# Fifth weight tile split inside each stage's opening, a third place for shifted copies, and a gate product in four column groups

**Profile.** One profiled execution on the slowest core, in us unless ns is written; L12 is line 12 of the kernel. 1 busy time (PEld: TensorE's weight loads), 2 busy tenths in 40 slices (PEclk: granted clock), 3 DMA queues, 4 the chain that ended last, 5 costly groups with the idle time before them and its releaser, 6 DMA issues.

```text
span 3261.7 us, 63178 instructions
## 1 busy us (share of the span) xinstructions
PE 3090.0 (95%) x26619; PEld 2839.4 (87%) x26619; DVE 1327.6 (41%) x1960; ACT 1047.3 (32%) x1535; POOL 201.0 (6%) x290
## 2 busy tenths in 40 slices
PE   7999999999999999899999997899999999999998
PEld 6888999999976666599999983789999888899998
DVE  3545544324450111254442444454432454644422
ACT  2433222222265444442222321532222343322222
POOL 1002000014000000020000200010000100200001
PEclk9999999999979999999999999999999999999999
DMA  3233323323204999922333234222332223423331
GB/s 103 71 97 104 91 85 91 98 63 89 80 29 185 356 389 388 358 78 78 90 91 98 72 88 107 62 71 86 90 100 83 65 64 98 123 77 90 94 95 46
DMA packets 479759, 377.08 MB, mean 116 GB/s; under 512 B 27945, under 2 KB 440030, under 8 KB 479612
## 3 DMA queue, kind: packets, MB, share of 16 engines
q1 hardware_dynamic: 466544, 358.22, 34.7%
q10 hardware_dynamic: 11020, 16.22, 1.4%
q0 software_dynamic: 2048, 0.53, 0.2%
HBM read 348.81 MB, written 17.26 MB: 112 GB/s over the span
## 4 chain that ended last, share of the span: by engine, by line
PE 88%; ACT 4%; DVE 3%; SPq 1%; issue 1%; POOL 1%; ACTq 0%; DMA 0%; POOLq 0%; DVEq 0%
PE acc L923 63%; PE acc L993 4%; PE acc L1488 3%; PE acc L1457 2%; PE acc L1529 2%; PE acc L957 2%; PE acc L1004 1%; SPq L748 1%; ACT mix L2865 1%; PE acc L1051 1%; PE acc L1368 1%; PE acc L1649 1%; DVE wsp L1742 1%; PE acc L1472 1%; PE acc L1420 1%
## 5 line engine op out<-in xcount | busy, mean ns | idle before, releaser
L1742 DVE TENSOR_TENSOR wsp<-ring,wsp 128x1024 fp32r<-128x1024 f32 (+1 forms) x344 | 455.8, 1326 | 1126.3 <-ACT wsp L2493 1126.2
L923 PE MATMUL acc<-h_hi,wsp 128*128 128x272 f32 x5248 | 879.7, 289 | 24.1 <-DVE wsp L1742 24.1
L923 PE MATMUL acc<-h_lo,wsp 128*128 128x272 f32 x4192 | 874.9, 290 | 0.0
L2493 ACT ACTIVATE wsp<-ring 128x1024 fp32r<-128x1024 f32 (+1 forms) x344 | 384.3, 1119 | 1384.6 <-PE acc L923 1330.8
L923 PEld LDWEIGHTS acc<-h_hi,wsp 128*128 128x128 f32 x5248 | 745.0, 190 | 24.5 <-issue 24.5
L923 PEld LDWEIGHTS acc<-h_lo,wsp 128*128 128x128 f32 x4192 | 669.6, 191 | 0.0
L923 PE MATMUL acc<-i_hi,wsp 128*128 128x272 f32 x2432 | 419.3, 294 | 23.0 <-DVE wsp L1742 18.5
L923 PE MATMUL acc<-g_hi,wsp 128*128 128x272 f32 x2640 | 438.7, 288 | 0.0
L923 PEld LDWEIGHTS acc<-i_hi,wsp 128*128 128x128 f32 x2432 | 353.5, 194 | 25.9 <-DVE wsp L1742 10.6
L923 PEld LDWEIGHTS acc<-g_hi,wsp 128*128 128x128 f32 x2640 | 371.7, 188 | 0.0
L923 PE MATMUL acc<-g_lo,wsp 128*128 128x272 f32 x1320 | 272.4, 288 | 0.0
(11 more groups left out here) (414 smaller groups left out, 3130.9 us busy)
## 6 DMA issues: line engine op xcount, KB each, us to landing
ring<-in_ffn_w SPq DMA_DIRECT2D x176, 512.0 KB, 3.8
mix<-in_cache_fox_v SPq DMA_DIRECT2D x96, 512.0 KB, 9.6
mix<-in_cache_fox_k SPq DMA_DIRECT2D x92, 512.0 KB, 9.0
ring<-in_ffn_w SPq DMA_DIRECT2D x64, 704.0 KB, 4.4
big<-in_cache_fox_k SPq DMA_DIRECT2D x32, 512.0 KB, 8.1
big<-in_cache_fox_v SPq DMA_DIRECT2D x32, 512.0 KB, 12.8
ring<-in_conv_w SPq DMA_DIRECT2D x24, 512.0 KB, 4.0
mix<-big SPq DMA_DIRECT2D x128, 67.4 KB, 2.1
```

The lines of the kernel that those rows point to most:

```text
L923: last = pe.matmul(acc[:, bank + h, 0:HALF], wsp[:, s, w, k * P:(k + 1) * P], rhs[:, k0 + k, h * HALF:(h + 1) * HALF], start=start and k = ...
L1742: dve.tensor_tensor(wsp[:, s, 1, 0:tiles * P], ring[:, slot, 0:tiles * P], wsp[:, s, 0, 0:tiles * P], ALU.subtract).then_inc(wlo_done, 1)
L2493: act.activation(wsp[:, slot % SPLITS, 0, 0:tiles * P], ring[:, slot, 0:tiles * P], ACT.Copy)\
```

**Starting point.**

| | us |
|---|---|
| median of 3 runs (lowest to highest) | 3252.77 (3252.06 to 3257.98) |
| the profiled execution | 3263.29 |
| its span in the profile | 3261.7 |
| TensorE matmul busy | 3090.0 (95%) |
| TensorE weight loads busy | 2839.4 (87%) |
| VectorE busy | 1327.6 (41%) |
| ScalarE busy | 1047.3 (32%) |
| GpSimd busy | 201.0 (6%) |
| granted TensorE clock, mean | 0.971 |

**Reference program.**

```python
def swiglu_ffn(h, w1, w3, w2):
    return (jax.nn.silu(h @ w1) * (h @ w3)) @ w2

def gla_mixer(x, s0, wq, wk, wv, wg1, wg2, bg, wr, gn, wo):
    ...
    logg = jax.nn.log_sigmoid(((x @ wg1) @ wg2 + bg).astype(f32))... / GLA_TAU   # wg1: 1024 x 16, wg2: 16 x 512
    ...

def conv_module(x, buf, w1, b1, wdw, bdw, lng, lnb, w2, b2):
    u = x @ w1 + b1
    a, g = jnp.split(u, 2, axis=-1)
    u = a * jax.nn.sigmoid(g)
    ext = jnp.concatenate([buf.astype(u.dtype), u], axis=1)
    y = lax.conv_general_dilated(ext, wdw[:, None, :], ...)      # depthwise, 31 taps
    ...

for i in range(DEPTH):
    x = x + rmsnorm(mixer(rmsnorm(x, norm_g[i, 0])), norm_g[i, 1])
    x = x + rmsnorm(swiglu_ffn(rmsnorm(x, norm_g[i, 2]), ...), norm_g[i, 3])
```

**Change tried.**

1. In the opening of all eight stages, the split of the fifth tile (`high(0, ...)` on ScalarE, `low(0, ...)` on VectorE) is issued ahead of the norm's root instead of behind the evictions. The loops behind the openings leave it out there.
2. In the convolution the copies of tile 2 get a place of their own, so that three sets are issued before the last projection has ended, and the places of tiles 4 to 7 move. The loads of the output weights are issued behind all copies. VectorE waits for the third tile's taps before it writes sample outputs of tile 4.
3. In GLA the product with `wg1` (1024 x 16) keeps its eight contraction steps, but the steps go in turn to four groups of 32 columns. `wg1` is stored twice side by side, the partial sums lie on all 128 partitions, and the product with `wg2` (stored eight times) adds them, with a factor of 0.5.

```diff
 # stage_start, ScalarE
                 act.activation(big[:, 0:KD, HALVES[1]], xT[:, :, HALVES[1]], ACT.Square).then_inc(xs_done, 1)
+                high(0, KD, 16 * (b0 // RING + 2), b0 + RING - 1)
                 act.wait_ge(acc_full[6], t.full[6] + 1)
                 act.wait_ge(rstd_done, roots[0])
 # stage_start, VectorE
                     dve.tensor_tensor(dst, big[:, 0:n, :], big[:, n:2 * n, :], ALU.add).then_inc(sum_done, 1)
                     t.sum += 1
+                low(0, KD, s0 + 5)
                 dve.wait_ge(acc_out[6], t.out[6] + 1)
                 dve.reciprocal(rinv[:, 6:6 + PT + 1], rcol[:, 6:6 + PT + 1]).then_inc(rstd_done, 1)
 # ffn, VectorE (ScalarE likewise)
                 gated(0, 0, p0)
-                with dve.Fori(0, KF // 2 - 1) as it:
-                    low(0, KD, it * RING + (s0 + 5))
+                def four(it):
                     gates(1, it, it * 2 + (p0 + 1))
                     low(1, KD, it * RING + (s0 + 6))
                     gated(1, it, it * 2 + (p0 + 1))
                     ...
+                with dve.Fori(0, KF // 2 - 2) as it:
+                    four(it)
+                    low(0, KD, it * RING + (s0 + 9))
+                four(KF // 2 - 2)
 # gla and fox, VectorE
-                    if n + 2 >= RING:
+                    if n + 2 > RING:
                         low((n + 2) % RING, KD, s0 + n + 3)
 # conv, SyncE
-                shifts(0)
-                shifts(1)
+                for m in range(3):
+                    shifts(m)
                 sp.wait_ge(blk_done, t.blk)
-                shifts(2)
                 shifts(3)
+                for m in range(4, KD):
+                    sp.wait_ge(shift_in[m % 4], 16 * TG * CG)
+                    if m > 4:
+                        sp.wait_ge(taps_used, m - 4 if m < KD - 1 else 4)
+                    shifts(m)
                 wo = w_view(conv_w2[0])
                 for m in range(RING):
                     load(wo, KD, 0, m, m, blk_done, t.blk + m + 1 - RING)
-                for m in range(4, KD):
-                    sp.wait_ge(taps_used, m - 3)
-                    shifts(m)
 # gla, TensorE
-                for k in range(KD):
-                    for h in range(2):
-                        last = pe.matmul(acc[0:RANK, h, 0:HALF], wg1_sb[:, k, :], xT[:, k, HALVES[h]],
-                                         start=(k == 0), stop=(k == KD - 1))
+                for h in range(2):
+                    for k in range(KD):
+                        g = k % GATE_GROUPS
+                        last = pe.matmul(acc[32 * g:32 * (g + 1), h, 0:HALF],
+                                         wg1_two[:, k].rearrange("p a r -> p (a r)"),
+                                         xT[:, k, HALVES[h]], start=k < GATE_GROUPS, stop=k >= KD - GATE_GROUPS,
+                                         skip_group_check=True, tile_position=(0, 32 * g))
```

More of the change, by code:

```diff
@@ L141, in build @@
         assert KF * TOK + SPLITS * 2 * KF2 * P <= 17664
-        wg2_sb = sil[0:RANK, 1, 0:GH * DK]
-        lowr = sil[0:RANK, 0, :]
+        GATE_GROUPS = P // 32
+        wg2_sb = sil[:, 1, 0:GH * DK]
+        lowr = sil[:, 0, :]
+        assert 2 * RANK == 32
         acc = ctx.enter_context(nc.psum_tensor("acc", [P, 8, 512], F32))
@@ L224, in build @@
         assert M1 + 4 * ST + 2 * P <= M1 + KD * TOK and M1 + KD * TOK + P <= KF * TOK
+        wg1_two = part(KD * TOK, KD * 2 * RANK).rearrange("p (k a r) -> p k a r", k=KD, a=2)
+        assert KD * TOK + KD * 2 * RANK <= M0
         v4 = part(KD * TOK, DV)
@@ L359, in shifted @@
         def shifted(m):
-            at = (C2, C2 + KD * TOK // 2, 0, KD * TOK // 2)[m % 4]
+            if m == 2:
+                return bflat[:, dw0 + 4 * TOK:dw0 + 4 * TOK + CG * (ZW + 1)].rearrange("p (g t) -> p g t", g=CG)
+            at = (C2, C2 + KD * TOK // 2, None, 0, KD * TOK // 2, C2, C2 + KD * TOK // 2, 0)[m]
             return part(at, CG * (ZW + 1)).rearrange("p (g t) -> p g t", g=CG)
@@ L516, in build @@
         GLA_BANKS = (0, 2, 0, 2, 0, 2, 4, 6)
-        VEC_FOX = 32 + 16 * (1 + P // FH)
+        VEC_GLA = 16 * (1 + P // RANK)
+        VEC_FOX = VEC_GLA + 16 * (1 + P // FH)
         LEAD = 2
@@ L579, in gla @@
                 sp.dma_start(wg1_sb[:], gla_wg1[j].rearrange("(k p) r -> p k r", p=P)).then_inc(vec_in, 16)
-                sp.dma_start(wg2_sb, gla_wg2[j]).then_inc(vec_in, 16)
+                for r in range(P // RANK):
+                    sp.dma_start(wg2_sb[r * RANK:(r + 1) * RANK, :], gla_wg2[j]).then_inc(vec_in, 16)
                 load_split(w_view(gla_wq[j]), GH, True)
@@ L953, in last_block @@
                             column_sums(0)
-                        elif h == 1 and k == min(8, ktiles - 1):
+                        elif h == 1 and k == 7:
                             spread_half(0)
@@ L1871, in gla @@
                 stage_start(3 * j, 0, i_hi, (3 * j - 1, 3, hT) if j else None)
-                dve.wait_ge(vec_in, 32 + (VEC_FOX if j else 0))
+                dve.wait_ge(vec_in, VEC_GLA + (VEC_FOX if j else 0))
                 at = 12 * j * KD
-                dve.tensor_tensor(wg1_sb[:], wg1_sb[:], vecs[:, at:at + KD].rearrange("p (k r) -> p k r", r=1)
-                                  .to_broadcast([P, KD, RANK]), ALU.mult).then_inc(wgg_done, 1)
+                dve.tensor_tensor(wg1_two, wg1_sb[:].rearrange("p k (a r) -> p k a r", a=1)
+                                  .to_broadcast([P, KD, 2, RANK]), vecs[:, at:at + KD]
+                                  .rearrange("p (k a r) -> p k a r", a=1, r=1).to_broadcast([P, KD, 2, RANK]),
+                                  ALU.mult).then_inc(wgg_done, 1)
                 for n in range(2 * GH):
-                    if n + 2 >= RING:
+                    if n + 2 > RING:
                         low((n + 2) % RING, KD, s0 + n + 3)
@@ L1883, in gla @@
                 dve.wait_ge(acc_full[0], t.full[0] + 1)
-                dve.tensor_tensor(two(lowr), acc[0:RANK, 0:2, 0:HALF], two(rstd[0:RANK, :]), ALU.mult)\
+                dve.scalar_tensor_tensor(out=two(lowr), in0=acc2(0), scalar=0.5, in1=two(rstd[:]),
+                                         op0=ALU.mult, op1=ALU.mult)\
                    .then_inc(acc_out[0], 1)
@@ L2398, in conv @@
                 for n in range(RING, 2 * KD):
-                    low(n % RING, KD, s0 + n + 1)
+                    if n > RING:
+                        low(n % RING, KD, s0 + n + 1)
                     if n >= 7 and n % 2 == 1:
@@ L2409, in conv @@
                 for m in range(KD):
+                    if m == 4:
+                        dve.wait_ge(taps_used, 3)
                     step(dve.tensor_tensor(windows, sample_windows(m),
@@ L2526, in stage_start @@
             def stage_start(layer, which, hi):
+                b0 = t.blk
                 if not t.post:
-                    for n in (2, 3):
+                    for n in range(LEAD, RING):
                         high(n, KD, 16, None)
@@ L2587, in gla @@
                 stage_start(3 * j, 0, i_hi)
-                for n in range(RING, 2 * GH + 2):
+                for n in range(RING + 1, 2 * GH + 2):
                     high(n % RING, KD, 16 * (b0 // RING + n // RING + 1), b0 + n - 1)
@@ L2722, in ffn, with four @@
                 silu(0, o[0] + 1)
[L2724 to L2728, removed]
+                def four(it):
+                    silu(1, it + (o[4] + 1))
+                    high(1, KD, (it + (l0 + 2)) * 16, it * RING + (b0 + 4))
+                    high(2, KD, (it + (l0 + 2)) * 16, it * RING + (b0 + 5))
+                    silu(0, it + (o[0] + 2))
+                    high(3, KD, (it + (l0 + 2)) * 16, it * RING + (b0 + 6))
+                with act.Fori(0, KF // 2 - 2) as it:
+                    four(it)
+                    high(0, KD, (it + (l0 + 3)) * 16, it * RING + (b0 + 7))
+                four(KF // 2 - 2)
                 l1 = l0 + KF // 2
@@ L2752, in fox @@
                 stage_start(1, 0, i_hi)
-                for n in range(RING, 2 * KD + 2):
+                for n in range(RING + 1, 2 * KD + 2):
                     high(n % RING, KD, 16 * (b0 // RING + n // RING + 1), b0 + n - 1)
@@ L2920, in conv @@
                 t.use(0)
-                for n in range(RING, 2 * KD):
+                for n in range(RING + 1, 2 * KD):
                     high(n % RING, KD, 16 * (b0 // RING + n // RING + 1), b0 + n - 1)
```

**After the run.** Faster: a run takes 1.8% less time than it did.

The changed kernel takes 3197.8 us (median of 4 runs, 3195.82 to 3200.49), the kernel before, in the same comparison, 3255.38 us. The ratio is 0.9821, with a 95% interval of 0.9807 to 0.9834: 58 us, or 54 to 63 us, are gone. The forecast was 61 us less, 3192 us, in a range of 3177 to 3212.

A forecast was written before the change was run, and what follows sets the result against it. The prediction took TensorE to bound the kernel, so only its idle and half-clock stretches could be won. FFN openings 24, mixers' openings 11, convolution 17 and gate 9 sum to 61 us less: 3192 us, range 3177 to 3212.

The forecast's parts named there:

- The FFN openings: Start of each FFN: TensorE starts 4.5 us earlier and should keep 2.4 GHz; net 5.9 us, four times, 24 us.
- The mixers' openings: Openings of two GLA, FoX and the convolution: shorter waits and kept clock, 10 us together for GLA and FoX, convolution about 1.
- small idles may still drop the clock: Openings: short idle stretches of TensorE may still lower its clock, which would take back 3 us an opening.
- The convolution: Taps waiting for copies: one set of sixteen fewer 11 us, weight loads moved behind 4, restarts about 2; 17 us.
- about 2 us of restarts at a low clock: Convolution: restarts at a low clock go, about 2 us, counted on top of the copies' 11 and the loads' 4.
- The gate: GLA gate: product falls from 7.45 to 1.9 us, but VectorE's eviction limits the gain to 4.4 us, twice, 9 us.
- The other side: Eight openings: early split waits for fifth tile's weights, root and spread some 9 us late; costs 70 us, about 3262 us.

**Why the prediction was right, and by how much its terms were off.**

The kernel went from 3255.4 to 3197.8 us (ratio 0.9821, 0.9807 to 0.9834), and the main cause is the fifth tile's early split: with it alone the kernel takes 33 us less (ratio 0.9899, 0.9881 to 0.9917) of the 58 us. The convolution's copies alone give 14.6 us (9 to 20) and the gate product alone 12.4 us (8 to 17). The three ratios multiply to 0.9817. The times thus bear out each part's direction and rough size; the single terms of the forecast are judged below by traces, one execution of each kernel.

**The FFN openings: 24 us forecast, 22 measured.** The forecast said that TensorE waits 6.0 us for the fifth tile's remainder and then runs 5.6 us at the 1.2 GHz level, and that with the early split only a wait of 1.5 us for the first pair of banks is left, too short to cost the clock, and about 1.2 us for the sixth tile. After the change the waits are 1.53 and 0.74 us, the clock is 1.00 over both tiles in all four openings, and the four openings gained 22.3 us by the traces. Layer 0's, from which the term was taken, gained 6.0 us (5.9 forecast); the other three, for which it was only multiplied, gained 5.3 to 5.6. That the half clock came from the idling was an inference. It was shown by filling the old wait with 14 matmuls that do nothing: the wait stayed, the clock stayed at 1.00, and the kernel got 7.5 us faster (ratio 0.9977, 0.9965 to 0.9990), 2.1 us an opening by the trace. So of an opening's 5.6 us, about 3.5 were the wait and 2.1 the clock behind it. The Trainium skill ("TensorE: Matmul & The Clock Gate", "What's actually happening") says that the reduced clock is the default and that activity lifts it; the trace agrees, since activity without any use held it at 1.00 over the whole 6.2 us.

**The mixers' openings: 11 us forecast, 13 measured** with the early split alone (11 in the whole change). With the split alone the two GLA and FoX gave 3.2 us each, about as forecast (2 of wait and 1.5 of clock). The term mis-sized is the convolution's, put at 1 us because of the transposes in between: it gained 3.4 us, since its wait fell from 2.83 to 0.47 us and 1 us of clock came with it. The forecast also feared that small idles may still drop the clock. Apart from the convolution's opening, where it falls with and without the change, that happened once in the whole change: behind 1.96 us of idling in layer 0's GLA opening the clock stood at half for 3.4 us, which left this opening 1.6 us of gain; behind the same idling in layer 3 it stayed at full.

**The convolution: 17 us forecast, 14.6 measured** (14.4 in the trace). The mechanism, that the taps wait for SyncE's issues of copies at 0.66 to 0.68 us each on average, holds. Moving the four loads of output weights back ahead of the copies gave 3.7 us back in the trace (4 forecast), which leaves 10.7 us for the set of sixteen copies (11 forecast). The term that failed was "about 2 us of restarts at a low clock", added on top. Before, two tiles' taps ran slowly behind a wait, 8.75 and 8.39 us where others take 7.08. The second is still there (8.77 us, behind a wait of 4.3 us). The first had a wait for copies behind it, 1.44 us, so the copies and not its speed set when the next taps began: its gain is inside the copies' 10.7 us and may not be counted again.

**The gate: 9 us forecast, 12.4 measured,** with 9 inside the interval of 8 to 17; the traces gained 6.2 and 5.9 us in the two GLA layers, where 4.4 us each were forecast. The product took 2.04 us (1.9 forecast), and the next step did wait for VectorE's eviction, as forecast; so in layer 3 the saving of 5.5 us was cut to 4.8 us between the gate and the next weights. The Trainium skill says the same of packing in general ("TensorEngine Tiling (Array Packing)", "PSUM Bottleneck"): the copy out of the accumulators may bind once TensorE is faster. The trace agrees, with the 0.7 us that this wait took from the saving. What the forecast left out is the clock behind the gate: before, the next 7 us of weights ran at a mean clock of 0.67 with 39 matmuls, and with the product in four column groups alone at 1.00 with 56. That is worth 2.4 and 2.0 us in the two layers, of which about 1 us was lost again to a longer wait for the next remainder.

**The other side.** The feared stall, the fifth tile's weights arriving late with the root and the spread behind them, did not appear: in layer 0's FFN opening VectorE had finished the early remainder 3.4 us before the root's reciprocal was due, and in all eight openings TensorE reached the spread as soon as before, to 0.03 us over the last 20.

By the traces of the parts the terms come to 22, 13, 14 and 12 us, errors of -2, +2, -3 and +3 that cancel by luck. The total of these terms is 62 us by the traces and 58 us (54 to 63) by the times, where 61 were forecast. The openings and the copies rest on a mechanism that was right; the gate's term lacked the clock.

Not settled: a fourth edit in the diff, the spread for the FFN's last block one contraction step earlier, was run only in the whole change. The three parts' product leaves no gain for it that could be measured.

**What to carry to other kernels.**

When an in-order engine prepares work for another, look at what the prepared item really depends on; here the split needed only a free place and loaded weights, yet it stood behind evictions that wait for the norm. Price an idle stretch of TensorE with the half-clock stretch behind it: here that was 2.1 us on average behind each 6.0 us of idling. But a term read in one opening is not the same in the next (6.0 us of gain in one, 5.3 in another), and time won from the clock ahead of a wait can be lost in that wait. And where many small DMAs feed an engine, count the issues ahead of the last needed one, other loads on the same queue included: here sixteen copies were worth 10.7 us and four loads 3.7.

**What the hardware showed that was not expected.**

- Fourteen useless float32 matmuls in each of four waits of 6 us made the kernel 7.5 us faster, by keeping the granted clock at 1.00.
- In the kernel before the clock fell at the gate with little idling. In layer 3 it fell 3.5 us into the 16-row products (16*128), which had followed 7.5 us of 16-column products (128*16) and 0.81 us of idling; 1.62 us more of idling came only after the fall. With the four groups it stayed at 1.00, although the idle times there are 1.8 and 1.62 us. Idling alone does not sort these cases. Which of the two products' shapes matters was not tried.
- The same idling did not always cost the clock. Behind 1.96 us it fell in one GLA opening of the changed kernel and not in the other. Behind 3.50 us in layer 3's GLA opening it fell in the kernel before (0.86 over the 12.4 us behind the spread), and it was 1.00 throughout in the kernel with the filled FFN waits, which leaves that opening as it was.
- In FoX's prompt scores, with TensorE busy for 88% of the window or more, the mean clock lay between 0.68 and 0.93 from one kernel's profile to another's, at unchanged code. A difference of two single profiles can carry some 9 us of this.
